# A transformer pair on one core: token tiles loaded ahead of the first conditioning pair, tokens scaled before they are transposed, and three projection units begun pair by pair

## The chip, the cores and the metric

The kernel runs on one core of one Trainium2 chip. The metric is the device time of one execution in microseconds (us). Engines are TensorE (PE), VectorE (DVE), ScalarE (ACT), GpSimd (POOL) and SyncE (SP, which here only issues transfers).

## The reference, cut to what matters

Two transformer blocks are computed one after the other on 512 tokens of width 1024, in float32. The change touches only how the first block begins:

```python
c_act = jax.nn.silu(c)
mod = (c_act @ ada_w[l] + ada_b[l])[:, None, :]
sh_t, sc_t, g_t, sh_c, sc_c, g_c = jnp.split(mod, 6, axis=-1)
h = rms_norm(x, tm_pre_g[l]) * (1.0 + sc_t) + sh_t
...
p = split_columns(h @ w_in)
...
bg, cg, xv = jnp.split(p["sc"], 3, axis=-1)
y_sc = (bg * causal_dwconv(cg * xv, sc_dw_w)) @ w_sc_out
```

So nothing can be projected before h is there, and h needs two things: 1/rms of each token, and the shift and scale that come out of the first third of `c_act @ ada_w` ("conditioning").

## The kernel before

Every engine has its program written out by hand in order; semaphores are the only link between them. Activations lie transposed: a tile of 128 features (a "chunk", 8 of them) by 512 tokens. Weights pass through two slots: `w_raw` is loaded by SP in "units" of 128x2048 (1 MB), ACT rounds it to `w_hi` (`split`), DVE or POOL subtracts to get `w_lo` (`lo`), and PE multiplies three times for each product: hi by hi, hi by lo, lo by hi (`three`, lines 1335 to 1337). A unit of `w_in` is 256 columns, so 8 chunks x 2 output tiles x 3 = 48 matmuls of 512 columns. The first three units are those of the short convolution (`sc`), then come two of `conf`.

The conditioning matrix is loaded in 8 pieces of 1 MB; piece j and piece 4+j make "pair" j, which gives shift and scale of chunks 2j and 2j+1. DVE sums six of its eight row blocks with weights from `c_act` (`ada_sum`, lines 2032 and 2034), PE takes the other two with 16 matmuls of one column (`ada_begun`, line 1473) and adds DVE's sum with 8 more (`ada_ended`, line 1481). DVE then writes `mod` and `gain` (`ada_pair`).

Before the change x is transposed as it was loaded (32 transposes of 128x128, line 1437, into tiles `xT`); ACT copies it out to `x`; the token factors become a diagonal matrix that PE spreads over all partitions (line 1498) and ACT copies to `rstd`; `norm_pair` on DVE computes `tbuf = x * gain * rstd` (line 2061), ACT adds the shift and rounds to `h_hi` (line 759), DVE forms `h_lo` (line 2066). PE multiplies chunk pairs of unit 0 as they become ready (`first_unit`), and only after all of it turns the small parameter vectors and takes units 1 and 2 whole.

Where the loads are issued, in one queue of SP: conditioning pair 0, the four tiles of x, unit 0, pairs 1 and 2, pair 3 (behind the last transpose of x, since it lands where x lay), unit 1.

Of the kernel before, what the change touches and what calls it, by code (L numbers as in the profile page):

```python
# [5 lines left out]
FP32 = mybir.dt.float32  # L6
# [142 lines left out]
def program(nc, A, out):  # L149
# [10 lines left out]
    with ctx:  # L160
# [56 lines left out]
        ada_pairs = [area(at, KT, 4 * P) for at in (4864, 4864 + 2 * UNIT, 4864 + 4 * UNIT, 0)]  # L217
# [83 lines left out]
        def wait_full(eng, t, i=0):  # L301

            s, n, step = t.full
            eng.wait_ge(s, n + i * step)
# [76 lines left out]
        def take(name, banks, n=1, times=1):  # L381
            T.setdefault(name, []).extend(tiles.take(banks, times) for _ in range(n))
# [4 lines left out]
        take("vec", AUX)  # L387
        take("xT", AUX + GEMM[:2], KT)
        take("ss0", HOLD)
        take("ada0", GEMM[2:], 4)  # L390
        take("vec", AUX, len(VECTORS) - 1)
        for name, n in (("sc", 6), ("conf", 4), ("ifa", 1), ("ml", 8)):
            take(name, GEMM, n)
# [101 lines left out]
        def _(sp):  # L495
# [43 lines left out]

            for n in (0, 4):  # L540
                ada_load(sp, n)
            for tt in range(TT):
                sp.dma_start(x_tok[:, tt, :], A["x"][0, tt * P:(tt + 1) * P, :]).then_inc(sem(f"x_in{tt}"), 16)

            u = U["sc"]
            cols(u, w, KT, C_SC + MIX, MIX)
            for n in (1, 5, 2, 6, 3, 7):
                if n == 3:
                    wait_full(sp, T["xT"][KT - 1])
                ada_load(sp, n)  # L550
            u += 1
            for c0 in (C_SC + 2 * MIX, C_SC, C_CONF + MIX, C_CONF):
                cols(u, w, KT, c0, MIX)
                u += 1
# [78 lines left out]
        def _(pool):  # L633
            pool.dma_start(cst[:, 0:2 * P], A["consts"][:, 0:2 * P]).then_inc(sem("consts_in"), 16)
            pool.dma_start(bias_if[:, 0:1], A["ml_i_bias"].rearrange("a h -> h a")).then_inc(sem("bias_in"), 16)
            pool.dma_start(bias_if[:, 1:2], A["ml_f_bias"].rearrange("a h -> h a")).then_inc(sem("bias_in"), 16)
            pool.dma_start(gl_low[:, S:S + MIX], A["gla_w_a2"][0]).then_inc(sem("bias_in"), 16)
            for g in range(2, len(VECTORS)):
                vector_load(pool, g)
            pool.dma_start(cst[:, 2 * P:], A["consts"][:, 2 * P:N_CONST]).then_inc(sem("consts_rest"), 16)  # L640
            pool.memset(eps, EPS).then_inc(sem("eps_set"), 1)
            pool.memset(one, 1.0).then_inc(sem("eps_set"), 1)
# [12 lines left out]
            for u in range(2, IFA + 1):  # L655
                lo(u)
# [73 lines left out]
        def _(act):  # L730
# [55 lines left out]
            wait_read(act, T["vec"][0])  # L786
            act.activation(c_act, col("c", 0, KT), ACT.Silu).then_inc(sem("c_act"), 1)
            log_and_exp()

            for tt in range(TT):  # L790
                act.wait_ge(sem(f"x_in{tt}"), 16)
                unused = (sq, tbuf)[tt % 2].rearrange("p a b -> p (a b)")
                ins = act.activation(unused, x_tok[:, tt, :], ACT.Square, accum_out=rstd_tok[:, tt:tt + 1])
                ch.link(ins)
            act.wait_ge(sem("eps_set"), 2)
# [3 lines left out]
            def x_copied(cs):  # L799
                for c in cs:  # L800
                    t = T["xT"][c]
                    wait_full(act, t)
                    act.activation(x[:, c, :], bank[t.bank][:, :], ACT.Copy).then_inc(sem("x_ready"), 1)
                    act.wait_ge(sem("x_ready"), c + 1)
                    act.nop().then_inc(read[t.bank], 1)

            x_copied(range(3))
            split(0)
            t = T["ss0"][0]
            wait_full(act, t)  # L810
            release(act.activation(rstd[:, :], bank[t.bank][:, :], ACT.Copy, scale=float(D)), t)
            x_copied(range(3, 5))
            norm_hi(0, range(2))
            x_copied(range(5, KT))
            norm_hi(0, range(2, 6))
            u = U["sc"]
            split(u + 1)
            norm_hi(0, range(6, KT))
            for c in range(2):
                out_of(T["sc"][c], sc_c[:, c, :], ACT.Copy)  # L820
            for k in (2, 3, 4):
                split(u + k)
# [505 lines left out]
        def _(pe):  # L1328
# [160 lines left out]
            ada_begun(0)  # L1489
            for tt in range(TT):  # L1490
                pe.wait_ge(sem(f"x_in{tt}"), 16)
            x_turned(range(4))
            pe.wait_ge(sem("eps_set"), 2)
            ada_ended(0)
            t = T["ss0"][0]
            wait_free(pe, t)
            pe.wait_ge(sem("x_diagonal"), 1)
            done(pe.matmul(bank[t.bank][:, :], const("ones_d"), tbuf[:, 0, :], start=True, stop=True), t)
            x_turned(range(4, KT))
            weights_ready(u)  # L1500
            def first_unit(j):
                fresh_units(u, T["sc"][0:2], (2 * j, 2 * j + 1), j == 0)

            ada_begun(1)
            first_unit(0)
            ada_ended(1)
            ada_begun(2)
            ada_ended(2)
            ada_begun(3)
            first_unit(1)  # L1510
            ada_ended(3)
            first_unit(2)
            first_unit(3)
            hseen[0] += KT
            pe.wait_ge(sem("consts_rest"), 16)
            for g in range(1, len(VECTORS)):
                turn_vectors(g)
            for k in range(1, 3):
                column_unit(u + k, T["sc"][2 * k:2 * k + 2])
# [465 lines left out]
        def _(dve):  # L1985
# [69 lines left out]
            def norm_pair(j):  # L2055

                for c in (2 * j, 2 * j + 1):
                    if c >= 2:
                        dve.wait_ge(sem("h_ready"), c - 1)
                    dve.wait_ge(sem("x_ready"), c + 1)  # L2060
                    dve.scalar_tensor_tensor(out=tbuf[:, c % 2, :], in0=x[:, c, :], scalar=gain[:, 0, c:c + 1], in1=rstd[:, :],
                                             op0=ALU.mult, op1=ALU.mult).then_inc(sem("h_t"), 1)
                for c in (2 * j, 2 * j + 1):
                    hn[0] += 1
                    dve.wait_ge(sem("h_hi"), hn[0])
                    dve.scalar_tensor_tensor(out=h_lo[:, c, :], in0=tbuf[:, c % 2, :], scalar=mod[:, c:c + 1],
                                             in1=h_hi[:, c, :].bitcast(FP32), op0=ALU.add, op1=ALU.subtract).then_inc(sem("h_ready"), 1)

            ada_sum(0, ada_pairs[0])
            dve.wait_ge(sem("x_rms"), 1)  # L2070
            dve.tensor_tensor(tbuf[:, 0, :].rearrange("p (a b) -> p a b", a=TT), ident.unsqueeze(1).broadcast_to([P, TT, P]),
                              rstd_tok.unsqueeze(2).broadcast_to([P, TT, P]), ALU.mult).then_inc(sem("x_diagonal"), 1)
            lo(U["sc"])
            ada_pair(0)
            wait_read(dve, T["ss0"][0])
            norm_pair(0)
            for j in range(1, 4):
                ada_sum(j, ada_pairs[j])
                if j > 1:
                    ada_pair(j - 1)  # L2080
                    norm_pair(j - 1)
            ada_pair(3)
            norm_pair(3)
            dve.wait_ge(sem("consts_rest"), 16)
            lo(U["sc"] + 1)
            for g in range(1, len(VECTORS)):
                take_vectors(g)

# [837 lines left out]
```

## Time and profile before

| | |
|---|---|
| median of 3 runs | 1638.09 us (1637.9 to 1638.98) |
| the profiled execution | 1641.38 us, span of its trace 1639.6 us |
| PE | busy 1606.7 us, 98% of the span |
| DVE, ACT, POOL | 56%, 38%, 14% |
| mean granted clock of TensorE | 0.991 |

PE is busy nearly all the time, so a stage is worth what it keeps PE from its stream of 512-column matmuls. A row of the timeline gives the start in us, the busy time, engine, line, operation, what is written from what, and in brackets the idle time before it and who ended it. The granted clock stands as a share: 1.00 is 2.4 GHz, 0.50 is 1.2 GHz.

### The profile page before, as it was taken

What the parts mean: (1) busy time and instruction counts of PE and PEld (TensorE: products, weight loads), DVE (VectorE), ACT (ScalarE), POOL (GpSimd) and SP (SyncE); (2) the same over time, 40 slices, a digit from 0 to 9 for tenths busy, and PEclk for the clock granted to TensorE, in tenths of its full rate; (3) what the DMA queues carried; (4) which work ended last, traced back from release to release, by engine and by line L of the source; (5) the groups of instructions that cost most, each with busy time, mean ns of one, the idle gap of its engine ahead of it and who ended that gap; (6) DMA issues with size and microseconds to landing.
All of it is one profiled execution on the core that took longest, in us unless ns stands there. A gap on an engine that the chain in (4) does not pass through costs nothing.

```text
span 1639.6 us, 20475 instructions
## 1 busy us (share of the span) xinstructions
PE 1606.7 (98%) x7834; PEld 1318.0 (80%) x7834; DVE 917.6 (56%) x1294; ACT 618.1 (38%) x813; POOL 235.0 (14%) x131
## 2 busy tenths in 40 slices
PE   5999999999999999999999999999999999999998
PEld 4888788778888888888888877777888888888887
DVE  4659454448787644444333777767245555566233
ACT  4343353233234633333323622344444433334223
POOL 2220024220002011111000000343333111111000
PEclk9999999899999999999999999999999999999999
DMA  9332222218662233333222243221123333333221
GB/s 334 85 103 87 68 78 81 74 33 265 216 205 77 78 103 95 85 102 102 103 102 84 71 124 97 84 78 60 56 91 97 96 102 102 86 93 103 103 99 54
DMA packets 189158, 170.46 MB, mean 104 GB/s; under 512 B 9543, under 2 KB 176804, under 8 KB 189092
## 3 DMA queue, kind: packets, MB, share of 16 engines
q1 hardware_dynamic: 171168, 150.16, 29.9%
q10 hardware_dynamic: 16948, 16.89, 3.2%
q0 software_dynamic: 976, 2.52, 0.4%
q8 instruction: 44, 0.72, 0.2%
q14 instruction: 22, 0.18, 0.0%
HBM read 165.54 MB, written 2.10 MB: 102 GB/s over the span
## 4 chain that ended last, share of the span: by engine, by line
PE 93%; DVE 3%; ACT 2%; DMA 1%; issue 0%; SPq 0%; POOL 0%; DVEq 0%; ACTq 0%
PE bank L1335 22%; PE bank L1337 21%; PE bank L1336 21%; PE bank L1350 7%; PE bank L1351 6%; PE bank L1352 6%; PE bank L1437 1%; PE bank L1934 1%; DMA work<-in_x 1%; PE bank L1646 1%; PE bank L1919 1%; PE bank L1877 1%; PE bank L1613 1%; PE bank L1557 1%; DVE work L2034 0%
## 5 line engine op out<-in xcount | busy, mean ns | idle before, releaser
L1335 PE MATMUL bank<-h_hi,w_hi 128*128 128x512 f32 (+1 forms) x1472 | 577.3, 392 | 2.9 <-DVE w_lo L1991 2.2
L1337 PE MATMUL bank<-h_hi,w_lo 128*128 128x512 f32 (+1 forms) x1472 | 568.5, 386 | 0.0
L1336 PE MATMUL bank<-h_lo,w_hi 128*128 128x512 f32 (+1 forms) x1472 | 568.1, 386 | 0.0
L1991 DVE TENSOR_TENSOR w_lo<-w_raw,w_hi 128x2048 fp32r<-128x2048 f32 x103 | 236.9, 2300 | 256.6 <-ACT w_hi L740 256.2
L740 ACT ACTIVATE w_hi<-w_raw 128x2048 fp32r<-128x2048 f32 x130 | 248.1, 1908 | 269.8 <-PE bank L1352 180.2
L1335 PEld LDWEIGHTS bank<-h_hi,w_hi 128*128 128x128 f32 x1472 | 277.7, 189 | 77.2 <-issue 18.6
L1337 PEld LDWEIGHTS bank<-h_hi,w_lo 128*128 128x128 f32 x1472 | 277.5, 189 | 56.0
L1336 PEld LDWEIGHTS bank<-h_lo,w_hi 128*128 128x128 f32 x1472 | 277.7, 189 | 54.1 <-issue 1.0
L652 POOL TENSOR_TENSOR w_lo<-w_raw,w_hi 128x2048 fp32r<-128x2048 f32 x27 | 124.9, 4624 | 513.3 <-ACT w_hi L740 513.3
L1350 PE MATMUL bank<-w_hi,y_hi 128*128 128x512 f32 x352 | 137.9, 392 | 0.0
L1352 PE MATMUL bank<-w_lo,y_hi 128*128 128x512 f32 x352 | 137.1, 390 | 0.0
L1351 PE MATMUL bank<-w_hi,y_lo 128*128 128x512 f32 x352 | 137.1, 389 | 0.0
L691 POOL TENSOR_TENSOR work<-work 128x512 f32 x44 | 57.0, 1296 | 447.7 <-ACT work L1122 447.7
L2576 DVE SCALAR_TENSOR_TENSOR work<-bank,par,work 128x511 f32<-128x511 f32 (+1 forms) x88 | 61.5, 743 | 77.8 <-ACT work L1116 77.8
L1352 PEld LDWEIGHTS bank<-w_lo,y_hi 128*128 128x128 f32 x352 | 66.1, 188 | 13.8
L1350 PEld LDWEIGHTS bank<-w_hi,y_hi 128*128 128x128 f32 x352 | 66.1, 188 | 13.5
L1351 PEld LDWEIGHTS bank<-w_hi,y_lo 128*128 128x128 f32 x352 | 66.1, 188 | 13.3
L2034 DVE SCALAR_TENSOR_TENSOR work<-work,small 128x256 f32<-128x256 f32 (+1 forms) x132 | 73.6, 557 | 4.7
L1116 ACT ACTIVATE work<-work,par 128x512 f32<-128x512 f32 x44 | 35.8, 815 | 106.8 <-DVE work L2565 106.8
L1116 ACT ACTIVATE work<-bank,par 128x512 f32<-128x512 f32 x44 | 30.0, 686 | 107.3 <-PE bank L1337 107.0
L2576 DVE SCALAR_TENSOR_TENSOR work<-work,par 128x511 f32<-128x511 f32 (+1 forms) x88 | 61.9, 746 | 9.6 <-ACT work L1116 9.6
L771 ACT ACTIVATE work<-bank,par 128x512 f32<-128x512 f32 x32 | 21.9, 686 | 113.9 <-PE bank L1337 113.9
(303 smaller groups left out, 1803.3 us busy)
## 6 DMA issues: line engine op xcount, KB each, us to landing
w_raw<-in_w_in SPq DMA_DIRECT2D x94, 512.0 KB, 4.6
w_raw<-in_ffn_w_up SPq DMA_DIRECT2D x44, 512.0 KB, 5.0
w_raw<-in_w_up SPq DMA_DIRECT2D x44, 512.0 KB, 5.0
work<-in_ada_w ACTq DMA_DIRECT2D x16, 1024.0 KB, 7.6
w_raw<-in_ffn_w_down SPq DMA_DIRECT2D x22, 512.0 KB, 3.9
w_raw<-in_w_down SPq DMA_DIRECT2D x22, 512.0 KB, 3.6
work<-in_ada_w SPq DMA_DIRECT2D x8, 1024.0 KB, 11.5
w_raw<-in_w_o SPq DMA_DIRECT2D x8, 512.0 KB, 4.3
```

Of the source, the lines that this page charges most:

```text
L652: pool.tensor_tensor(w_lo[u % 2][:, :], raw[u % 2][:, :], w_hi[u % 2][:, :].bitcast(FP32), ALU.subtract)\
L740: act.activation(w_hi[u % 2][:, :], raw[u % 2][:, :], ACT.Copy).then_inc(hi_done, 1)
L1116: act.activation(cbuf[:, k, part, :], src, ACT.Identity, scale=par[:, bass.ds(i * 2 + at, 1)], **kw).then_inc(sem("center" + n), 1)
L1335: pe.matmul(dst, w_hi[s][:, at:at + n], hi, start=first, stop=False, skip_group_check=onto)
L1336: pe.matmul(dst, w_hi[s][:, at:at + n], lo, start=False, stop=False, skip_group_check=onto)
L1337: return pe.matmul(dst, w_lo[s][:, at:at + n], hi, start=False, stop=last, skip_group_check=onto)
L1350: pe.matmul(dst, hi, w_hi[s][:, at:at + n], start=first, stop=False, skip_group_check=onto)
L1351: pe.matmul(dst, lo, w_hi[s][:, at:at + n], start=False, stop=False, skip_group_check=onto)
L1352: return pe.matmul(dst, hi, w_lo[s][:, at:at + n], start=False, stop=last, skip_group_check=onto)
L1991: dve.tensor_tensor(w_lo[u % 2][:, :], raw[u % 2][:, :], w_hi[u % 2][:, :].bitcast(FP32), ALU.subtract)\
L2034: ins = dve.scalar_tensor_tensor(out=unit[:, 0, :], in0=unit[:, k, :], scalar=c_act[:, k:k + 1], in1=unit[:, 0, :], op0=ALU.mult, op1=ALU.add)
L2576: ins = dve.scalar_tensor_tensor(out=c[:, back:S], in0=src[:, 0:S - back], scalar=w, in1=c[:, back:S], op0=ALU.mult, op1=ALU.add)
```

## The change

Loads: SP issues the four tiles of x first, then pair 0, unit 0, pair 1, unit 1, pair 2, and pair 3 behind the end of pair 0 (it now lands where pair 0 lay), then unit 2. POOL issues its small vector loads only when x is there, and the rest of the constants (868 KB) only when pair 3 is.

Tokens: x is still transposed unscaled (32 transposes, for the residual `x`), and a second time scaled: DVE scales the columns of chunks 0 and 1 by the token factor into `x_first`, ACT scales the others in place (`x_scaled`), and PE transposes them pair by pair into tiles `xr` (32 more). ACT then makes both `tbuf` and `h_hi` straight from PSUM with `gain` as scale and `mod` as bias (`pair_hi`), and DVE only subtracts (`pair_lo`). The diagonal, its spread matmul, the copy of `rstd` and `norm_pair` are gone. Unit 2 is split into `y_hi` and `y_lo`, so that three units are open at once.

```diff
+            for tt in range(TT):
+                sp.dma_start(x_tok[:, tt, :], A["x"][0, tt * P:(tt + 1) * P, :]).then_inc(sem(f"x_in{tt}"), 16)
             for n in (0, 4):
                 ada_load(sp, n)
-            for tt in range(TT):
-                sp.dma_start(x_tok[:, tt, :], A["x"][0, tt * P:(tt + 1) * P, :]).then_inc(sem(f"x_in{tt}"), 16)
...
-            wait_read(act, T["vec"][0])
-            act.activation(c_act, col("c", 0, KT), ACT.Silu).then_inc(sem("c_act"), 1)
-            log_and_exp()
-
             for tt in range(TT):
                 act.wait_ge(sem(f"x_in{tt}"), 16)
...
+            wait_read(act, T["vec"][0])
+            act.activation(c_act, col("c", 0, KT), ACT.Silu).then_inc(sem("c_act"), 1)
+            log_and_exp()
...
+            def pair_hi(j):
+
+                act.wait_ge(sem("pair_gain"), j + 1)
+                for c in (2 * j, 2 * j + 1):
+                    t, hn[0] = T["xr"][c], hn[0] + 1
+                    wait_full(act, t)
+                    kw = {"scale": gain[:, 0, c:c + 1], "bias": mod[:, c:c + 1]}
+                    if c >= 2:
+                        act.wait_ge(sem("h_ready"), c - 1)
+                    act.activation(tbuf[:, c % 2, :], bank[t.bank][:, :], ACT.Identity, **kw).then_inc(sem("h_t"), 1)
+                    act.activation(h_hi[:, c, :], bank[t.bank][:, :], ACT.Identity, **kw).then_inc(sem("h_hi"), 1)
+                    act.wait_ge(sem("h_hi"), hn[0])
                     act.nop().then_inc(read[t.bank], 1)
...
+            first_part(0, 0)
             ada_begun(1)
-            first_unit(0)
             ada_ended(1)
+            pair_turned(1)
             ada_begun(2)
+            first_part(1, 0)
             ada_ended(2)
+            pair_turned(2)
+            for m in range(2):
+                first_part(m, 1)
             ada_begun(3)
-            first_unit(1)
             ada_ended(3)
-            first_unit(2)
-            first_unit(3)
+            pair_turned(3)
+            for j in (2, 3):
+                for m in range(2):
+                    first_part(m, j)
+            pe.wait_ge(sem("consts_rest"), 16)
+            for j in range(3):
+                first_part(2, j)
+                for g in (2 * j + 1, 2 * j + 2):
+                    if g < len(VECTORS):
+                        turn_vectors(g)
+            first_part(2, 3)
...
             ada_sum(0, ada_pairs[0])
-            dve.wait_ge(sem("x_rms"), 1)
...
-            lo(U["sc"])
-            ada_pair(0)
-            wait_read(dve, T["ss0"][0])
-            norm_pair(0)
-            for j in range(1, 4):
-                ada_sum(j, ada_pairs[j])
-                if j > 1:
-                    ada_pair(j - 1)
-                    norm_pair(j - 1)
-            ada_pair(3)
-            norm_pair(3)
+            pair_gain(0)
+            lo(u)
+            pair_lo(0)
+            ada_sum(1, ada_pairs[1])
+            lo(u + 1)
+            pair_gain(1)
+            ada_sum(2, ada_pairs[2])
+            pair_lo(1)
+            pair_gain(2)
+            ada_sum(3, ada_pairs[3])
+            pair_lo(2)
+            pair_gain(3)
```

**VectorE, from its first instruction to the second conditioning pair.** The name `work` covers x, the conditioning pieces and more; `x_rms` says that the token factors are there. Before:

```order
L2021 COPY par<-bank4 128x96 [waits bank_full4]
L2032 TENSOR_SCALAR work<-work,small 128x512 [waits ada_in4,ada_in0,c_act]
L2034 SCALAR_TENSOR_TENSOR work<-work,small 128x512 [waits dve_step] x5
L2071 TENSOR_TENSOR tbuf<-cst,small 128x512 [waits x_rms]
L1991 TENSOR_TENSOR w_lo0<-w_raw0,w_hi0 128x2048 [waits w_hi_done]
```

Of the changed kernel, the same stretch (the scaling, two copies of x, and only then the sum of pair 0):

```order
L2088 COPY par<-bank4 128x96 [waits bank_full4]
L2138 TENSOR_SCALAR sq<-work,small 128x256 [waits x_rms,c_act]
L2138 TENSOR_SCALAR sq<-work,small 128x256 x3
L2142 COPY x<-bank2 128x512 [waits bank_full2]
L2142 COPY x<-bank3 128x512 [waits bank_full3]
L2099 TENSOR_SCALAR work<-work,small 128x512 [waits ada_in4,ada_in0]
L2101 SCALAR_TENSOR_TENSOR work<-work,small 128x512 [waits dve_step] x5
L2116 TENSOR_TENSOR mod<-bank7,par 128x2x2 [waits ada_turned]
L2119 SCALAR_TENSOR_TENSOR gain<-mod,par 128x2 [waits bank_read7]
L2058 TENSOR_TENSOR w_lo0<-w_raw0,w_hi0 128x2048 [waits dve_step,w_hi_done]
```

The sum of pair 0 stood ahead of the token factors and now stands behind them.

**TensorE, between the first and the second group of 512-column matmuls.** Rows of line 1511 are `ada_begun`, of 1519 `ada_ended`, of 1475 transposes of scaled tokens. Of the changed kernel:

```order
L1511 MATMUL bank6<-small,work 128x1 [waits ada_in1,ada_in5,c_act,bank_read6]
L1511 MATMUL bank6<-small,work 128x1 x7
L1519 MATMUL bank6<-small,work 128x1 [waits ada_summed]
L1519 MATMUL bank6<-small,work 128x1 x3
L1475 MATMUL bank4<-cst,work 128x128 [waits bank_read4,x_scaled]
L1475 MATMUL bank4<-cst,work 128x128 x3
L1475 MATMUL bank5<-cst,work 128x128 [waits bank_read5]
L1475 MATMUL bank5<-cst,work 128x128 x3
L1511 MATMUL bank7<-small,work 128x1 [waits ada_in2,ada_in6,c_act,bank_read7]
L1511 MATMUL bank7<-small,work 128x1 x7
L1381 MATMUL bank2<-h_hi,w_hi1 128x512 [waits bank_read2,h_ready,w_parted1]
```

Before, this place holds no transposes, and no work of unit 1 either:

```order
L1481 MATMUL bank3<-small,work 128x1 [waits ada_summed]
L1481 MATMUL bank3<-small,work 128x1 x3
L1473 MATMUL bank2<-small,work 128x1 [waits ada_in2,ada_in6,c_act,bank_read2]
L1473 MATMUL bank2<-small,work 128x1 x7
L1481 MATMUL bank2<-small,work 128x1 [waits ada_summed]
L1481 MATMUL bank2<-small,work 128x1 x3
L1473 MATMUL bank3<-small,work 128x1 [waits ada_in3,ada_in7,c_act,bank_read3]
L1473 MATMUL bank3<-small,work 128x1 x7
L1335 MATMUL bank0<-h_hi,w_hi0 128x512 [waits h_ready]
```

Unit 1 now has 12 matmuls between the second and the third pair, and 8 transposes stand ahead of them. (A row of one column stands for one matmul of the program and two executed.)

## Rows read from the trace of the kernel before

**Rows 1.** The page's first lines: span, then busy time of PE.
```profile
span 1639.6 us, 20475 instructions
PE 1606.7 (98%) x7834; PEld 1318.0 (80%) x7834; DVE 917.6 (56%) x1294; ACT 618.1 (38%) x813; POOL 235.0 (14%) x131
```

**Rows 2.** Waits in 0 to 110 us: who waited, total, times, longest.
```profile
PE bank L1437 <- DMA work<-in_x: 4.9, 1, 4.9
PE bank L1481 <- DVE work L2034: 3.0, 2, 1.5
```

**Rows 3.** Timeline of PE: start, busy, line, operation.
```profile
19.59 3.65 PE L1437 MATMUL bank<-cst,work 128*128 128x128 f32 x16 [4.88 <-DMA work<-in_x]
28.35 0.82 PE L1437 MATMUL bank<-cst,work 128*128 128x128 f32 x6
29.01 1.84 PE L1473 MATMUL bank<-small,work 128*128 128x1 f32 x16
30.71 0.48 PE L1335 MATMUL bank<-h_hi,w_hi 128*128 128x512 f32 x1
35.18 1.05 PE L1481 MATMUL bank<-small,work 128*128 128x1 f32 x8 [1.46 <-DVE work L2034]
41.24 3.55 PE L1473 MATMUL bank<-small,work 128*128 128x1 f32 x16
44.66 0.77 PE L1335 MATMUL bank<-h_hi,w_hi 128*128 128x512 f32 x1
48.62 0.40 PE L1335 MATMUL bank<-h_hi,w_hi 128*128 128x512 f32 x1
76.65 0.39 PE L1337 MATMUL bank<-h_hi,w_lo 128*128 128x512 f32 x1
78.92 0.39 PE L1335 MATMUL bank<-h_hi,w_hi 128*128 128x512 f32 x1
```

**Rows 4.** Granted clock by stretch: bounds, length, PE busy, clock, DMA share, GB/s.
```profile
35.00:37.00 2.00, 1.82 (x17) 1.00 1.09 347
37.00:39.00 2.00, 1.02 (x10) 0.83 1.10 349
47.00:49.00 2.00, 2.00 (x7) 0.60 0.00 0
```

**Rows 5.** Timeline of DVE.
```profile
25.13 2.29 DVE L1991 TENSOR_TENSOR w_lo<-w_raw,w_hi 128x2048 fp32r<-128x2048 f32 x1 [3.26 <-ACT w_hi L740]
30.71 0.48 DVE L2032 TENSOR_SCALAR work<-work,small 128x512 f32<-128x512 f32 x1
31.23 3.90 DVE L2034 SCALAR_TENSOR_TENSOR work<-work,small 128x512 f32<-128x512 f32 x5
105.10 1.29 DVE L2016 TENSOR_TENSOR y_lo<-work,y_hi 128x512 fp32r<-128x512 f32 x2
```

**Rows 6.** Timeline of ACT.
```profile
6.70 1.28 ACT L787 ACT_TABLE_LOAD   x1 [6.70 <-issue]
19.43 1.06 ACT L793 ACTIVATE tbuf<-work 128x1024 f32<-128x1024 f32 x1 [0.49 <-DMA work<-in_x]
20.61 0.30 ACT L796 ACTIVATE small<-small 128x4 f32<-128x4 f32 x1
20.94 0.21 ACT L797 ACTIVATE small<-small 128x4 f32<-128x4 f32 x1
23.18 1.91 ACT L740 ACTIVATE w_hi<-w_raw 128x2048 fp32r<-128x2048 f32 x1
55.43 1.28 ACT L771 ACTIVATE work<-bank 128x512 f32<-128x512 f32 x2 [2.55 <-PE bank L1337]
210.75 1.28 ACT L859 ACT_TABLE_LOAD   x1
212.04 2.19 ACT L859 ACTIVATE work<-work 128x512 f32<-128x512 f32 x4
```

**Rows 7.** DMA issues in 0 to 12 us: size each, median us to landing.
```profile
work<-in_x SPq DMA_DIRECT2D x4, 512.0 KB, 12.3
```

## What the change will do to the time

> **What bounds the kernel now.** I read the page first: PE is busy 98% of the span [rows 1], so time can only come from a stretch in which it waits or works slowly. The waits of the first 110 us put those at the start: 4.9 us for x, then 3.0 us for DVE's sums [rows 2]. The timeline of PE gives the yardstick. From 57 us on 512-column matmuls run without a gap, ten of them from 76.65 to 78.92 [rows 3], so 0.227 us each, and the first of unit 3 (`conf`) starts at 78.92: unit 0 has 48, units 1 and 2 have 96 x 0.227 = 21.8 us. Everything after is the same work in both kernels, so the change is worth what it does to 78.92. Before it the stream starts at 30.71 [rows 3]. From there PE has 144 matmuls (32.7 us), three times 16 and three times 8 one-column matmuls (1.84 and 1.05 each, 8.7 us), and the vectors (about 1 us): 42.4 us of work in 48.2. The other 5.8 us are waits and a low clock: it is granted 0.83 in 37 to 39 and 0.60 in 47 to 49, so it stands at 1.2 GHz from about 38.3 to 48.6 [rows 4]. There 16 one-column matmuls take 3.55 us, not 1.84, and the matmul of 44.66 is busy 0.77, that of 48.62 0.40 [rows 3]. Before the fall PE had been busy with one-column matmuls alone, 1.82 of 2 us in 35 to 37 at full clock [rows 4]. So busy time of that kind does not hold the clock up.
>
> **The change, step by step** (times from the start of the span; I walk the semaphores of the new order with durations of the rows).
>
> Token factors. ACT is free for the squares when its table is loaded, 6.70 + 1.28 = 7.98 [rows 6]. A square with its accumulator read is 1.06 + 0.19, less 0.1 of overlap; 20.61 - 19.43 = 1.18 with it [rows 6]; I take 1.2. x lands when? Before, its last tile was there at 19.4 [rows 6]. The 2.1 MB of conditioning ahead of it cost 2.1 / 0.348 = 6.0 us at the rate of rows 4, and the 868 KB of constants, now late, 2.5 us: 10.9, or 13.4 if the constants had cost nothing. With 10.9 the squares bound themselves: 7.98 + 4 x 1.2 = 12.8. Then two table loads stand in the way that were hidden: 1.28, silu 0.2, 1.28, Ln and Exp 0.3 + 0.2 with gaps: factors at 16.35. Before they came at 20.94 + 0.21 = 21.15 [rows 6], so 4.8 us are gained here.
>
> What a switch of tables costs: the load of 210.75 ends as the next activation starts, 212.04 [rows 6], 1.29 us in all, and that is in the sum. The Trainium skill (ScalarE: Activation LUTs, What ACT_TABLE_LOAD costs) puts a switch at about 2.66 us with its drain. By that the two would cost 2.7 us more and the gain below would shrink to some 0.5 us; the trace does not bear it out, so its 1.29 stands.
>
> First pair. DVE scales chunks 0 and 1, 4 x 0.26 (half of 0.48 [rows 5], with its fixed part): 17.5. DVE then copies two chunks (about 0.6 each): 18.7, and only now sums pair 0, 0.48 + 3.90 = 4.4 [rows 5]: 23.1. This sum was hidden before, in 11 to 16 us, and is still just hidden: PE has 24 transposes first. They take 3.65 / 16 = 0.22 us at the start and 0.12 at full clock (six starts from 28.35 in 0.82) [rows 3]; I take the slow price for the first 18 and the fast one for six: end 22.0. ACT copies six chunks at 0.6, scales four 256-column pieces (1.45; no row has that form, half and whole of the 0.64 of rows 6 bound it at 1.3 and 2.6) and splits unit 0, 1.91: 26.05. PE: 16 one-column matmuls behind ACT's copy at 22.7, 1.9, then 8, 0.95: 25.6; DVE's gain 26.0. So ACT's split and the gain come together. ACT's two outputs for each chunk, 0.65 each from PSUM (1.28 for two [rows 6]), and DVE's `lo`, 2.29 [rows 5], run side by side; `h_lo` of chunk 0, 0.65 (1.29 for two [rows 5]) is there at 29.1. The stream starts 1.6 us earlier than at 30.71, not 4.8: most of the gain goes into sum, copies and second transposes.
>
> From there two chains. DVE: `h_lo` to 29.7, sum 1 to 34.1, `lo` of unit 1 to 36.4, gain to 36.8, sum 2 to 41.2. PE: 12 matmuls. It had only one-column work for 4 us before them, so I expect the low clock, as at 44.66; there the clock was back 3.9 us after the first matmul [rows 3, 4]. Nine at 0.427 (half the rate) and three at 0.227: 33.65. One-column 1.87 and 0.95: 36.45. Eight transposes, 8 x 0.117 = 0.93: 37.4. One-column 1.87: 39.25. 12 matmuls of unit 1, 2.73: 42.0, so PE is behind DVE's 41.2 and from here PE itself is the bound: 0.95 + 0.93 + 24 matmuls 5.45 + 1.87 + 0.95 + 0.93 = 53.1, then 48 matmuls 10.9, unit 2 10.9 and five small vectors 0.7: 75.6. DVE and ACT have what is next about 4 us ahead (sum 3 at 47.3). Check by sums: PE's work from 29.1 is 42.4 - 0.3 + 24 transposes 2.8 = 44.9, and 1.6 for the clock: 75.6.
>
> What hides the rest. Constants: issued at about 42, landed by 52 even at 10 us, used at 64. Pair 3 waits for the end of pair 0, 25.6, behind about 3 MB still queued: hidden. Before, the last tile of x had 5.4 MB ahead and with it (pair 0, x, constants, vectors), 15.5 us at 0.348, and was there at 19.4: 3.9 us on top. Unit 1 has 8.7 MB: 25 + 3.9 = 28.9; ACT wants it at 28.8, DVE the result at 34.1: 5 us of cover. Pair 2, 10.9 MB: 35.2, wanted at 36.8, cover 1.6 us; if it is gone, each us late costs one less 0.8. `lo` of unit 3 waits on DVE behind the fifth vector: that is turned 2.7 us before unit 3 begins, and copy and `lo` take 0.25 + 2.29. Cover 0.1, so a cost of 0 to 0.5, none taken. POOL's `lo` of unit 2 (4.6 us, hidden) becomes one on DVE where DVE waits.
>
> Sum: 78.92 - 75.6 = 3.3 us less. The profiled execution's 1641.38 would be 1638.1; against the median of 1638.09 it is 1634.8, and with 0.2 for waits between engines 1635.0.
>
> **Rivals.** 0.2% of this kernel is 3.3 us, about what a measurement can tell from no change.
>
> A. *The start is fully exposed.* If x lands at 13.4 or at its old 12.3 us behind the issue [rows 7], some 14.8, the factors come 1.8 to 3.2 us later and all behind them moves along: 1636.6 to 1638. For: same queue, same rate. Against: nothing large is ahead of it.
>
> B. *The clock stays high* through the transposes from 17.5 on and the first 12 matmuls. Then ACT has its copies 1.4 us sooner, and DVE's chain instead of PE's reaches sum 2, at 39.8: `ada_ended` for it is done at 40.9, not 42.95: 2.0 us more, 1632.8. For: more 128-column work than before in 10 to 22. Against: the silent 3 to 4 us ahead of the stream.
>
> C. *Slower:* the clock does not come back with the first 12 matmuls. The program then gives PE 16 and 8 one-column matmuls, transposes and 16 more at 1.2 GHz: 3.45 + 1.75 + 1.7 + 3.45, then 12 at 0.427, 5.1, and 8, 1.75. From 34.2 that is 51.4 instead of 42.95, 8.4 us later: 1643.3. It decides at one place: whether at 35 us the clock is 1.00. For: at 39 to 45 before, a like mixture ran at 0.50. Against: 12 matmuls follow each other without a gap, 5 us at the low rate.
>
> D. *One fall more in the middle*, at about 38, where 48 one-column matmuls surround eight transposes: the 12 matmuls of unit 1 at the low rate, 2.4 us: 1637.4.
>
> **Chances.** Forecast and what lies within 1 us of it 0.40; A 0.18; B 0.17; C 0.10; D 0.15. The forecast lies at the edge of the 3.3 us, so half of it counts as faster, with all of B, and a little of others that I size too high: 0.42. Slower: C, and a little for a late pair 2 or a shifted fall of the clock further on: 0.12. Within 0.2%: 0.46. Range: from B less 1 us to D and A with 1 to 2 us: 1631.5 to 1640.0; the likeliest one's own range is 1633.8 to 1636.
>
> **What would show it.** Factors at 16.4 (last Exp of ACT's chain); sum 0 on DVE from about 18.7; first 512-column matmul at 29.1; clock 1.00 again by 33 and held; no wait of PE for DVE's third sum; `conf` at 75.6. I am wrong if the first matmul is not between 28 and 31, if the clock stands at 0.50 beyond 35, if PE waits for pair 2's transfer, or if time moves after `conf`, which I say is the same work. The first is the weakest step, as its ACT and DVE rows are the ones with no equal before.

## The result and the profile after

The changed kernel is slower, by less than two thousandths: 1643.49 us median of 20 runs (1639.33 to 1644.3) against 1639.82 (1637.9 to 1641.66) for the kernel before, ratio 1.0018 with a 95% interval of 1.0012 to 1.0024. That is 3.0 us by the ratio. I had forecast 1635.0 with a range of 1631.5 to 1640.0: the sign was wrong, and the measured time lies outside the range. Of the 8.5 us between them 1.7 are not of the change: I had added the forecast to the median of three runs, 1638.09, and the 20 runs of the kernel before gave 1639.82.

The profiled execution took 1642.51 us. The first line of its page, and the waits of PE, in total us, times and longest:

```profile
span 1640.7 us, 20562 instructions
...
PE bank L1475 <- DVE sq L2138: 5.3, 1, 5.3
PE bank L1381 <- DVE w_lo L2058: 3.6, 1, 3.6
```

The waits of [rows 2], for x and for DVE's sums, are gone, and two others stand there: for the scaled tokens, and for the first `w_lo`. The timeline of PE answers to [rows 3] (L1475 transposes, L1511 and L1519 one-column matmuls, L1381 to L1383 the three products; 81.95 is the first matmul of `conf`):

```profile
17.53 1.97 PE L1475 MATMUL bank<-cst,sq 128*128 128x128 f32 x8 [5.27 <-DVE sq L2138]
30.10 0.77 PE L1381 MATMUL bank<-h_hi,w_hi 128*128 128x512 f32 x1 [3.57 <-DVE w_lo L2058]
35.36 2.16 PE L1511 MATMUL bank<-small,work 128*128 128x1 f32 x16
39.18 3.17 PE L1511 MATMUL bank<-small,work 128*128 128x1 f32 x16
42.21 0.77 PE L1381 MATMUL bank<-h_hi,w_hi 128*128 128x512 f32 x1
46.94 0.95 PE L1519 MATMUL bank<-small,work 128*128 128x1 f32 x8
54.14 1.84 PE L1511 MATMUL bank<-small,work 128*128 128x1 f32 x16
56.95 1.95 PE L1475 MATMUL bank<-cst,work 128*128 128x128 f32 x8
58.55 0.78 PE L1381 MATMUL bank<-h_hi,w_hi 128*128 128x512 f32 x1
...
81.95 0.39 PE L1373 MATMUL bank<-h_hi,w_hi 128*128 128x512 f32 x1
```

Its granted clock by stretch answers to [rows 4] (bounds, length, PE busy, clock, DMA share, GB/s):

```profile
34.00:36.00 2.00, 2.00 (x8) 0.50 1.09 348
36.00:38.00 2.00, 2.00 (x19) 1.00 1.09 346
38.00:40.00 2.00, 2.00 (x18) 0.86 1.10 349
40.00:42.00 2.00, 2.00 (x12) 0.50 1.10 347
46.00:48.00 2.00, 2.00 (x15) 0.94 0.77 311
56.00:58.00 2.00, 2.00 (x13) 0.62 0.03 8
```

The reader is to see three things. The stream starts at 30.10, hardly ahead of 30.71 in [rows 3]. The twelve matmuls behind it take from 30.10 to 35.36, 0.43 us each, since the clock is 0.50 (it stood there from 25.7 on, and came back at 36.0). And it falls twice more, at about 39.4 and 56.5. `conf` begins 3.03 us later than 78.92 [rows 3].

What the low clock costs is read from rows at either level. The twelve: 35.36 - 30.10 = 5.26, at 0.227 they are 2.73, so 2.5. The 16 one-column matmuls of 35.36 take 2.02 to the next start, those of 39.18 take 3.03, those of 54.14 take 1.70: 0.3 and 1.3. The twelve of 42.21 take 4.73: 2.0. Around 56.5 transposes and matmuls lose about 1.7. Together 7.8 us. In the kernel before the same reckoning gives 1.7 for the 16 of 41.24, 1.9 for the nine from 44.66 [rows 3] and 0.9 for the eight at 39.52, ahead of those 16: 4.5 us. The difference is 3.3, about the whole of the 3.03.

```profile
39.52 1.87 PE L1481 MATMUL bank<-small,work 128*128 128x1 f32 x8 [1.50 <-DVE work L2034]
```

What else changed between the start and `conf` nearly cancels. The start is 0.6 earlier, PE's two waits for DVE's sums are gone (3.3 from start to start), and the small vectors cost 0.4 instead of 1.1 with their wait: 4.6 less. Against that stand 2.6 for the 24 transposes, and 1.7 for the 16 one-column matmuls of pair 1. Those ran at 29.01 before [rows 3], ahead of the stream, and now run behind its start: 4.3 more.

Further on the order of the same work is unchanged, but not its time. In its profiled execution the kernel before had a low stretch at 154.4 to 157.8 where the changed one had none, and a later line of PE, the same work in both, started at 279.5 before and at 280.9 after:

```profile
L1613 PE MATMUL bank<-tbuf,sq x32: 592/643/1116, 279.5 to 341.6; 128*64 128x512 f32 x32
...
L1680 PE MATMUL bank<-tbuf,sq x32: 592/643/1113, 280.9 to 342.8; 128*64 128x512 f32 x32
```

So of 3.03 us 1.1 were left at the end of these two executions. Single profiles differ by such stretches: that of the kernel before, 1641.38, lies 1.6 above the median of its 20 runs, that of the changed kernel 1.0 below. The verdict is that of the 20 runs.

The chain ahead of the stream, ACT and then DVE, answers to [rows 5, 6]:

```profile
16.01 0.21 ACT L812 ACTIVATE small<-small 128x4 f32<-128x4 f32 x1
24.83 1.90 ACT L756 ACTIVATE w_hi<-w_raw 128x2048 fp32r<-128x2048 f32 x1
27.05 0.78 ACT L829 ACTIVATE tbuf<-bank,mod,gain 128x512 f32<-128x512 f32 x1 [0.32 <-DVEq L2133]
```

```profile
18.59 0.48 DVE L2099 TENSOR_SCALAR work<-work,small 128x512 f32<-128x512 f32 x1
26.57 0.16 DVE L2116 TENSOR_TENSOR mod<-bank,par 128x4 f32<-128x4 f32 x1 [3.57 <-PE bank L1519]
27.11 2.29 DVE L2058 TENSOR_TENSOR w_lo<-w_raw,w_hi 128x2048 fp32r<-128x2048 f32 x1 [0.18 <-DVE gain L2119]
```

The token factors come at 16.22 (forecast 16.35), 4.9 us sooner than before, and almost none of it reaches the stream. DVE sat idle 3.57 us before 26.57 until PE had ended pair 0, and PE then waited 3.57 us for `w_lo`: the two waits follow each other, and PE's is spent with nothing to hold the clock.

### The profile page after: what moved, and what is told of

The parts are those of the page before. It is cut to its first block, busy times and chain, and to the rows that moved or that the text cites. A ratio compares the mean times of both kernels' runs of the same rounds, so it can differ in the third digit from the quotient of the medians.

```text
span 1640.7 us, 20562 instructions
## 1 busy us (share of the span) xinstructions
PE 1608.8 (98%) x7864; PEld 1320.6 (80%) x7864; DVE 917.8 (56%) x1293; ACT 627.9 (38%) x827; POOL 226.3 (14%) x129
## 4 chain that ended last, share of the span: by engine, by line
PE 94%; DVE 3%; ACT 2%; issue 1%; ACTq 0%; DMA 0%; POOL 0%; SPq 0%; DVEq 0%
PE bank L1373 21%; PE bank L1375 21%; PE bank L1374 21%; PE bank L1388 7%; PE bank L1390 6%; PE bank L1389 6%; PE bank L1475 1%; PE bank L1381 1%; PE bank L2001 1%; PE bank L1382 1%; PE bank L1383 1%; PE bank L1713 1%; PE bank L1986 1%; PE bank L1944 1%; PE bank L1680 1%
## 5 line engine op out<-in xcount | busy, mean ns | idle before, releaser
L1373 PE MATMUL bank<-h_hi,w_hi 128*128 128x512 f32 (+1 forms) x1424 | 556.3, 391 | 2.7 <-DVE w_lo L2058 2.0
L1375 PE MATMUL bank<-h_hi,w_lo 128*128 128x512 f32 (+1 forms) x1424 | 548.1, 385 | 0.0
L1374 PE MATMUL bank<-h_lo,w_hi 128*128 128x512 f32 (+1 forms) x1424 | 547.6, 385 | 0.0
L1373 PEld LDWEIGHTS bank<-h_hi,w_hi 128*128 128x128 f32 x1424 | 267.5, 188 | 74.6 <-issue 18.4
L1375 PEld LDWEIGHTS bank<-h_hi,w_lo 128*128 128x128 f32 x1424 | 267.5, 188 | 54.0
L1374 PEld LDWEIGHTS bank<-h_lo,w_hi 128*128 128x128 f32 x1424 | 267.7, 188 | 52.2 <-issue 1.0
L668 POOL TENSOR_TENSOR w_lo<-w_raw,w_hi 128x2048 fp32r<-128x2048 f32 x25 | 116.1, 4644 | 501.1 <-ACT w_hi L756 501.1
```

The lines of the kernel that those rows point to most:

```text
L668: pool.tensor_tensor(w_lo[u % 2][:, :], raw[u % 2][:, :], w_hi[u % 2][:, :].bitcast(FP32), ALU.subtract)\
L1373: pe.matmul(dst, w_hi[s][:, at:at + n], hi, start=first, stop=False, skip_group_check=onto)
L1374: pe.matmul(dst, w_hi[s][:, at:at + n], lo, start=False, stop=False, skip_group_check=onto)
L1375: return pe.matmul(dst, w_lo[s][:, at:at + n], hi, start=False, stop=last, skip_group_check=onto)
```

## Experiments

Theory 1: the slower time is the clock of TensorE, which the new order lets fall more often. Theory 2: it is the chain of work ahead of and between the matmuls. All kernels below but three (the loads alone, and the two attempts at the kernel before) start from the changed one. "Conf" is the start of the first matmul of `conf` in the profile. The fillers are float32 matmuls of 256 columns whose result nothing reads (each stands as two in the rows); nothing of the computation is left out in any run.

### Four fillers in the wait ahead of the stream

```diff
+            def warm(count):
+
+                for _ in range(count):
+                    pe.matmul(bank[T["sc"][0].bank][:, 0:2 * P], ident, cst[:, 0:2 * P], start=True, stop=True)
...
             ada_ended(0)
+            wait_free(pe, T["sc"][0])
+            warm(4)
             first_part(0, 0)
```

> The changed kernel with four float32 matmuls of 256 columns that nothing reads, put on PE between the end of conditioning pair 0 and the first 512-column matmul, where PE waits 3.57 us for VectorE. Theory 1 (the clock): the 12 matmuls after the wait run at 0.43 us each because the clock fell in the wait and before it; with the wait filled the clock is 1.00 earlier, at the best before the first of the 12, and the third unit (conf) begins up to 2.4 us before 81.95. Theory 2 (the chain): the late sum of pair 0, the copies and the scaling set the start at 30.1 and the clock is a side effect; the fillers change nothing at 30.1 and conf stays within 0.5 us of 81.95. Against the kernel before: theory 1 0 to +2 us, theory 2 +3 us or more.

Measured: 1641.82 us median, ratio to the kernel before 1.0012 (1.0003 to 1.0021), conf at 79.66. PE's timeline, and its clock in three stretches:

```profile
30.05 0.75 PE L1381 MATMUL bank<-h_hi,w_hi 128*128 128x512 f32 x1
33.22 1.84 PE L1511 MATMUL bank<-small,work 128*128 128x1 f32 x16
```

```profile
27.00:31.00 4.00, 4.00 (x11) 0.54 1.10 348
31.00:36.00 5.00, 4.94 (x35) 1.00 1.09 348
36.00:46.00 10.00, 10.00 (x51) 0.66 1.10 354
```

The stream starts where it did, 30.05 for 30.10, so no wait became shorter; the same twelve matmuls end at 33.22, not 35.36, and conf comes 2.3 us earlier, though work was added. The fall in the middle (37.48 to 44.31) is still there.

### Fillers in both waits

```diff
                     if tt == TT - 1:
                         done(mm, T["xT"][c])
+            for _ in range(6):
+                pe.matmul(bank[7][:, 0:2 * P], ident, cst[:, 0:2 * P], start=True, stop=True)
             pair_turned(0)
...
             ada_ended(0)
+            wait_free(pe, T["sc"][0])
+            warm(6)
             first_part(0, 0)
```

> As the run with four fillers, but six there and six more in the earlier wait of PE, 5.27 us between the first 16 transposes and the scaled ones. Theory 1 (the clock): the 24 transposes of 17.5 to 22.7 run at 0.12 us instead of 0.21, ScalarE's copies, the split and the gain come 1 to 1.5 us earlier, the first 512-column matmul starts at 28.5 to 29 and runs at 0.23, and conf begins 3 to 5 us before 81.95, at 77 to 79, as early as in the kernel before or earlier. Theory 2 (the chain): the start is set by ScalarE and VectorE, not by the transposes, and moves by less than 0.5 us from 30.1; conf stays at 81 to 82.

Measured: 1640.45 us, ratio 1.0003 (0.9994 to 1.0012), conf at 79.41.

```profile
18.14 1.91 PE L1475 MATMUL bank<-cst,work 128*128 128x128 f32 x16
23.64 4.52 PE L1553 MATMUL bank<-cst 128*128 128x256 f32 x12
27.82 0.58 PE L1381 MATMUL bank<-h_hi,w_hi 128*128 128x512 f32 x1
```

At the full clock 16 transposes take 1.91 us where 3.41 stood, and the stream starts at 27.82, 2.3 us sooner: the start itself depended on the clock, which theory 2 did not allow for. It came sooner than theory 1 had it too (28.5 to 29). Fillers were no guarantee: the clock fell once more at 24.1, while those of the second wait ran (23.64), and was back at 27.6. Conf was forecast at 77 to 79 and missed that by 0.4, as a low stretch from 34.35 to 44.60 took most of it back. Ahead of that stretch PE waited 1.04 us for the transfer of pair 2, which landed at 35.47.

### The loads alone, in the kernel before

```diff
-            for n in (0, 4):
-                ada_load(sp, n)
             for tt in range(TT):
                 sp.dma_start(x_tok[:, tt, :], A["x"][0, tt * P:(tt + 1) * P, :]).then_inc(sem(f"x_in{tt}"), 16)
+            for n in (0, 4):
+                ada_load(sp, n)
```

> The kernel before with one part of the change alone: SyncE issues the four tiles of x ahead of conditioning pair 0, all else as before, so ScalarE has silu and its table load done before the squares and PE has begun pair 0 before the transposes. Theory 1 (the clock costs, the early loads help): token factors at about 16.5 to 17 instead of 21.15, first 512-column matmul 2 to 4 us before 30.71, conf 1 to 4 us before 78.92, faster than before by up to 3 us. Theory 2 (the chain behind the factors is the bound): the wait moves to pair 0, which now lands at about 14 to 15, its sum on VectorE ends at 19.5, and the gain is 1 us or less.

Measured: 1643.16 us, ratio 1.0022 (1.0012 to 1.0033), conf at 83.23. First DVE, then PE:

```profile
19.93 0.48 DVE L2032 TENSOR_SCALAR work<-work,small 128x512 f32<-128x512 f32 x1 [10.12 <-DMA work<-in_ada_w]
```

```profile
19.93 3.54 PE L1473 MATMUL bank<-small,work 128*128 128x1 f32 x16 [10.42 <-DMA work<-in_ada_w]
33.77 0.80 PE L1335 MATMUL bank<-h_hi,w_hi 128*128 128x512 f32 x1 [0.65 <-DVE h_lo L2066]
```

Theory 1's gain did not come, and theory 2 was too hopeful too. The wait moves to pair 0, as it said, but pair 0 lands at 19.9, not 14 to 15, and the stream starts 3.1 us later than before. In the kernel before both engines take pair 0 first: DVE sums it ahead of everything else, and PE's one-column matmuls of it stand ahead of the transposes of x. So x, there early, is transposed only at 23.33, where it was 19.59 before [rows 3]. Loading x ahead costs time by itself in this order: 3.1 of the 4.3 us by which conf is late stand in the start. A low stretch from 40.0 to 53.7, longer than that of the kernel before, is in the rest.

Here POOL still issues the 868 KB of constants early; in the run below, where they are put off, DVE starts the same sum at 17.25 without a wait. That the constants make the difference is likely but not shown: no run moves them alone.

### Pair 0 ahead of the unscaled transposes

```diff
+            ada_begun(0)
+            ada_ended(0)
             x_turned(range(4, KT))
-            ada_begun(0)
-            ada_ended(0)
             first_part(0, 0)
...
             x_copied(range(2))
-            x_copied(range(4, KT))
-            x_scaled(1, 2)
             split(u)
             pair_hi(0)
+            x_copied(range(4, KT))
+            x_scaled(1, 2)
             split(u + 1)
...
+            ada_sum(0, ada_pairs[0])
             for c in (2, 3):
...
-            ada_sum(0, ada_pairs[0])
             pair_gain(0)
```

> The changed kernel with conditioning pair 0 moved ahead of the 16 unscaled transposes of chunks 4 to 7 on PE, those transposes put where PE waited for VectorE, the sum of pair 0 ahead of VectorE's two copies, and ScalarE's split of unit 0 and first outputs ahead of its other copies. Nothing is added or left out. Both theories agree that it helps and differ in how much. Theory 1 (the clock): first 512-column matmul at 27 to 28 instead of 30.1, with the clock at 1.00 there because 128-column work fills the wait, conf at 75 to 78, 1 to 3 us faster than the kernel before. Theory 2 (chain only): the start moves by 2 to 3 us but the 12 matmuls still run at 0.43, conf at 79 to 80.

Measured: 1639.63 us, ratio 1.0002 (0.9993 to 1.0012), conf at 78.86.

```profile
24.13 3.65 PE L1476 MATMUL bank<-cst,work 128*128 128x128 f32 x16
27.84 0.76 PE L1382 MATMUL bank<-h_hi,w_hi 128*128 128x512 f32 x1
...
36.03 3.06 PE L1512 MATMUL bank<-small,work 128*128 128x1 f32 x16 [0.79 <-DMA work<-in_ada_w]
```

The start moves by 2.3 us and conf by 3.1. But the transposes, one behind the other from 24.13, ran at the low clock to their end (0.23 us each), and so did the first matmuls: the clock was back at 29.7 only, and fell again at 36.6. For conf neither was right: 78.86 lies between the two ranges, nearer that of theory 2 (79 to 80). Theory 1 had the start (27 to 28) but not the clock there, and theory 2 had all twelve matmuls at 0.43, where only four were. With the earlier start PE also waits 0.79 us for the transfer of pair 2, at 36.03.

### The same with the 512-column matmuls spread

```diff
-            first_part(0, 0)
+            first_part(0, 0, (0,))
             ada_begun(1)
+            first_part(0, 0, (1,))
             ada_ended(1)
             pair_turned(1)
+            first_part(1, 0, (0,))
             ada_begun(2)
-            first_part(1, 0)
+            first_part(1, 0, (1,))
             ada_ended(2)
             pair_turned(2)
-            for m in range(2):
-                first_part(m, 1)
+            first_part(0, 1)
             ada_begun(3)
+            first_part(1, 1)
             ada_ended(3)
```

(The third argument names the chunks.)

> The kernel with pair 0 moved first, and besides the 512-column matmuls of PE spread between the one-column ones without adding any: six, then the 16 of pair 1, then six; six of unit 1 ahead of the 16 of pair 2 and six behind; 12 of unit 0 ahead of the 16 of pair 3 and 12 of unit 1 behind. Clock theory: the fall at 36.56 and that at 53.63 came because PE had little but one-column matmuls and transposes before them; with 512-column work among them the clock holds from 30 us on or falls once at most, conf begins at 75 to 77 instead of 78.86, and the kernel is 1.5 to 3.5 us faster than the kernel before. Rival (work and waits alone set the time, the order of the same matmuls does not matter): conf at 78.5 to 79.5, no change against the kernel before.

Measured: 1635.7 us, ratio 0.9974 (0.9964 to 0.9983), conf at 74.24. The clock, then one of the one-column groups:

```profile
27.00:31.00 4.00, 3.68 (x27) 1.00 1.10 348
31.00:36.00 5.00, 3.88 (x25) 1.00 1.09 347
36.00:46.00 10.00, 9.91 (x64) 1.00 1.10 354
```

```profile
37.22 1.84 PE L1512 MATMUL bank<-small,work 128*128 128x1 f32 x16
```

Not one matmul was added, removed or waited for less: PE is even less busy in 31 to 36 (3.88 of 5 us). Conf moves 4.6 us against the run above, from the clock, which is not recorded below 1.00 anywhere from the start to conf. Not all of the 4.6 is the spreading: the two programs are the same up to the sixth 512-column matmul, and yet these six took 1.47 us here and 2.35 there, where the clock came back only at 29.7. So 0.9 was chance between two executions. The ratios of all runs, 0.9974 and 1.0002, put the step at 4.6 us as well. This version beats both kernels.

### Spread, and nothing else

The same edit on PE in the changed kernel, with pair 0 where the change put it.

> The changed kernel with only that spreading of the 512-column matmuls, nothing moved or added otherwise. Clock theory: the stretch begins at the low clock here, at 30.1, and six matmuls followed by 16 one-column ones are too thin to bring it back, so the low stretch before 36 gets longer (into 39 or 43) while the later falls, at 39.43 and 56.50, go away: conf at 79.5 to 83. Rival (order of the same matmuls does not matter): 81.5 to 82.5 and the low stretches as in the changed kernel.

Measured: 1641.50 us, ratio 1.0018 (1.0006 to 1.003), conf at 81.55.

```profile
30.52 0.76 PE L1381 MATMUL bank<-h_hi,w_hi 128*128 128x512 f32 x1 [3.57 <-DVE w_lo L2060]
```

```profile
31.00:36.00 5.00, 5.00 (x20) 0.50 1.09 348
36.00:46.00 10.00, 10.00 (x42) 0.56 1.11 356
46.00:56.00 10.00, 10.00 (x66) 1.00 0.17 67
```

As expected of the clock, in both directions: one low stretch up to 44.83, and the falls at 39.4 and 56.5 gone. The order that held a high clock in the run above did not raise a low one here before 44.83, so it gives nothing (conf 81.55 for 81.95). Two of the ten runs took 1647.88, at a mean clock of 0.982 and 0.983, and the ratio contains them; by the two medians alone it would be 1.0011.

### Both cures in the changed kernel

Spread, and four fillers ahead of the stream.

> The changed kernel with both cures for the clock and nothing else: four float32 matmuls of 256 columns in PE's wait ahead of the first 512-column matmul, and the 512-column matmuls spread between the one-column ones. Pair 0, the copies and the split stay where the change put them, so the start stays at 30 to 30.5. Clock theory: each cure alone left or made a low stretch (the fillers alone 37.48 to 44.31 and 54.55 to 57.96, the spreading alone one to 44.83); together they leave none behind 31, conf begins at 76 to 77.5 instead of 81.95, and the kernel is 1 to 3 us faster than the kernel before. Rival (the late start is what costs): conf at 79 or later, not faster than before.

Measured: 1636.83 us, ratio 0.9981 (0.9972 to 0.999), conf at 75.91.

```profile
30.18 0.64 PE L1381 MATMUL bank<-h_hi,w_hi 128*128 128x512 f32 x1
...
75.91 0.39 PE L1373 MATMUL bank<-h_hi,w_hi 128*128 128x512 f32 x1
```

```profile
31.00:36.00 5.00, 4.90 (x34) 1.00 1.09 347
36.00:46.00 10.00, 9.69 (x63) 1.00 1.10 355
```

This settles it. The start is as late as in the changed kernel, 30.18, every chain of the change ahead of it is in place, work was added, and conf comes 6.0 us earlier. Two steps differ from the changed kernel here, but each has its own pair. Against the spread order without fillers only the fillers differ: conf 75.91 for 81.55, of which 0.34 is the start. Against the fillers without the spread order only the order differs, and the clock came back at 30.6 or 30.7 in both: conf 75.91 for 79.66. The mean granted clock of the runs says the same: 0.992 here, 0.988 with either cure alone and in the changed kernel. Against before it is 1.9 thousandths faster instead of 1.8 slower. Theory 2's late start is true, but worth 1.7 us (75.91 against 74.24), and it is not what made the change slower.

### Spread, pair 0 first, and fillers

Eight fillers behind the first 16 transposes, in the kernel that beat both.

> The spread kernel with pair 0 first, plus eight float32 matmuls of 256 columns that nothing reads in PE's wait of 4.8 us behind the first 16 transposes. Clock theory: the clock is 1.00 at 17 us, the first scaled transposes, the one-column matmuls of pair 0 and the 16 unscaled transposes take 1.1 + 1.9 + 1.0 + 1.9 us, not 2.0 + 3.4 + 1.8 + 3.7, the gain of pair 0 comes 1 to 1.5 us sooner, and the first 512-column matmul starts at 26 to 27 at full clock: conf at 74 to 76, 3 to 5 us faster than the kernel before. Rival (VectorE's sum of pair 0, ready at 21.7, and the split, ready at 21.9, hold the start): it moves by less than 0.5 us.

Measured: 1634.81 us, ratio 0.9971 (0.996 to 0.9982), conf at 73.69.

```profile
21.88 1.86 PE L1520 MATMUL bank<-small,work 128*128 128x1 f32 x8 [1.55 <-DVE work L2106]
...
27.31 0.47 PE L1382 MATMUL bank<-h_hi,w_hi 128*128 128x512 f32 x1
```

The rival was right: PE then waits 1.55 us for DVE's sum of pair 0, and the start moves by 0.5 us. The clock theory had the 16 unscaled transposes at 1.9 us; they took 3.61, as the clock had fallen again at 20.2 and came back at 27.1. Its interval overlaps that of the version without fillers, so they can't be told apart.

### Two attempts at the kernel before

Five fillers, two behind the first twelve matmuls and three behind the one-column matmuls of pair 2 (`warm` as above, into bank 4):

```diff
             first_unit(0)
+            wait_free(pe, T["vec"][3])
+            warm(2)
             ada_ended(1)
             ada_begun(2)
+            warm(3)
             ada_ended(2)
```

> The kernel before with five float32 matmuls of 256 columns that nothing reads: two behind the first 12 matmuls of unit 0, where PE waits 1.46 us, three behind the 16 one-column ones of pair 2, where it waits 1.50 us. Clock theory: the low stretch of 38.34 to 48.58, in which 16 one-column matmuls took 3.55 us and nine of 512 columns 0.43 each, goes or shrinks to one third, conf at 75.5 to 77.5, 1.5 to 3.3 us faster than before: the kernel before pays for the clock too, half of what the changed one pays. Rival: PE's waits for VectorE's sums bound that stretch, so conf stays within 0.7 us of 78.92.

Measured: 1639.61 us, ratio 1.0000 (0.9991 to 1.0009), conf at 78.66. Two shorter low stretches, 37.62 to 41.03 and 44.44 to 47.86, stood in place of one; the fillers ran partly at 0.50 themselves (2.91 us for the last three) and put off the end of pair 2 by 1 us. A miss for theory 1: these fillers are no cure there.

The first twelve matmuls split around the end of pair 1:

```diff
-            first_unit(0)
+            fresh_units(u, T["sc"][0:2], (0,), True)
             ada_ended(1)
+            fresh_units(u, T["sc"][0:2], (1,), False)
             ada_begun(2)
```

> The kernel before with the first 12 matmuls of unit 0 split, six ahead of the end of pair 1 and six behind it; nothing added. Clock theory: this stretch has only 12 such matmuls for three conditioning pairs, so spreading them can only put off the fall, from 38.34 to about 41.8; the 16 one-column matmuls of pair 3 then cost 1 to 1.7 us less, the nine slow ones of 512 columns stay slow: conf at 77 to 78, 1 to 2 us faster than before. Rival: order of the same matmuls does not matter, 78.5 to 79.3, same as before.

Measured: 1642.51 us, ratio 1.0012 (1.0003 to 1.0021), conf at 79.32. A miss again, and one that taught something. The program is word for word that of the kernel before until the sixth matmul, and yet:

```profile
28.30 2.79 PE L1473 MATMUL bank<-small,work 128*128 128x1 f32 x16 [2.09 <-DMA work<-in_ada_w]
30.95 0.77 PE L1335 MATMUL bank<-h_hi,w_hi 128*128 128x512 f32 x1
...
28.10:30.70 2.60, 2.40 (x15) 0.70 1.09 347
```

At this place the kernel before was granted 1.00 and its first matmul was busy 0.48 [rows 3]. In this execution the clock stood at 0.50 from 29.13 to 39.37. So the same instructions may find either level, execution by execution. What PE did ahead of them was not the same: here the 16 transposes of 24.30 took 1.91 us, PE was done sooner and waited 2.09 us for the transfer of pair 1, and the clock fell behind that wait; in the kernel before they took 2.72 us, and there was no wait. The split did not hold the clock, as it was not high to begin with. The runs fall in two groups, four at 1638.9 to 1640.3 and seven at 1641.9 to 1644.5. The profiled execution, 1639.34, is of the first, so what makes the median slower stands in no trace, and is left open.

## Why the prediction was wrong, step by step

- **Token factors at 16.35, table switches at 1.29.** Right: 16.22. The table load of 14.39 in the changed kernel is 1.28 long, and Ln starts at 15.68, behind it at once. By the figure of the Trainium skill (ScalarE: Activation LUTs, What ACT_TABLE_LOAD costs) it would have come 1.4 us later for each of the two; the trace does not show that.
- **First matmul at 29.1.** It was 30.10, 1.0 late. I had let the last six of the 24 transposes run at the full clock; all but the last few took 0.21, so ACT's last copy, the split (24.83 for 24.1) and with it the gain slipped. Then the one-column matmuls of pair 0 began at 23.39, not 22.7, and their end took 1.33 us, not 0.95. ACT's outputs with scale and bias from PSUM took 0.78, not 0.65.
- **The clock back 3.9 us after the first matmul, and held.** This is the step that failed. It was back 5.9 us after it (36.0), fell at 39.4 and again at 56.5. I had priced the clock at 1.6 us; it cost 7.8. My own sign of being wrong, a clock of 0.50 beyond 35, came true. `conf` came 6.35 us late: 1.0 from the start and 6.2 from the clock, less 0.85, as the rest took 44.05 and not 44.9. By the rows the kernel before pays 4.5 us to the clock, so pricing it at 1.6 was a gain of 2.9, nearly all of the 3.3 that I forecast. Of the rivals, D (one fall more in the middle) and C (the clock does not come back with the first twelve) both describe parts of what happened, and neither the whole: C had it stay low to the third pair, and it was 1.00 from 36.0 to 39.4; D had one fall, not two. I gave them 0.15 and 0.10. I had seen the evidence, that the clock fell behind one-column matmuls in [rows 4], and used it once, for the start, but the new order has that same mixture ahead of pairs 2 and 3 as well.
- **42.4 us of work in 48.2 before.** Miscounted: of the three times 16 one-column matmuls only two lie behind 30.71, those of pair 1 ran at 29.01 [rows 3]. So it is about 40.7 of work, and 7.5 of waits and low clock, not 5.8. The number for the new order is not harmed, by luck: there the 16 of pair 1 do come behind the start.
- **PE itself is the bound from 42 on.** Right, and it is why each us at the low clock counted in full.
- **Pair 2 and pair 3, constants, `lo` of unit 3.** All hidden in the changed kernel, as forecast. Pair 2 was put at 35.2; where a run got to it early enough to wait, it landed at 35.47 and at 36.03.
- **After `conf` the same work takes the same time.** True of the work, not of the time: 3.03 us became 1.4 by 280 us, by one low stretch less.
- **Rival B**, the clock high from the start on, was priced at 1632.8. Fillers in both waits brought the start to 27.82 as it said, but not the time (1640.45), for the clock fell in the middle all the same.

## What to carry to other kernels

A stage whose order you rewrite for dependences has to be read a second time for what TensorE does between its wide matmuls: the same matmuls in another order were worth 4.6 us here where the clock was high at the start, more than the whole change, and nothing where it was low. Spread the wide work among one-column matmuls and waits rather than in blocks, and start from a high clock; in the changed kernel fillers alone gave about 1 us and the spread order nothing, both together turned 0.18% slower into 0.19% faster. And when a load is moved ahead, ask what it pushes back, here pair 0 by more than the tokens gained.

## What the hardware showed that I had not expected

- Sixteen transposes of 128x128 without a gap, with eight one-column matmuls and a wait ahead of them, left the clock at 0.50 until their end in one execution (24.13 to 27.8, 3.65 us); in another, of the same program up to there, they took 3.39 us and the clock was full when they ended. With fillers ahead of them 16 took 1.91 us.
- The record of the granted clock does not show every slow stretch. In the kernel before the 16 transposes of 19.59 took 3.65 us [rows 3], the price of the low level, and the granted clock reads 1.00 there; so it does in the spread version with pair 0 first, from 24 to 26, where transposes took about 0.21 us each. So the level is read from the durations too, above all ahead of the first fall on record.
- The same instructions found 1.00 in one execution and 0.50 in another at 29.2 to 30.7, with no wait of PE ahead of them in the first and one of 2.09 us in the second.
- Two versions whose clock held behind the start had the narrowest spread of times, 2.4 and 2.5 us (1634.52 to 1636.92 with pair 0 first), against 5.0 for the changed kernel (1639.33 to 1644.3). With eight fillers more it was 3.2, and the first attempt at the kernel before, whose clock did fall, had 2.7: this is a hint and no more, with 7 to 20 runs each.
